# VectorE makes the low half of a weight unit two units ahead of its attention steps instead of three

## The chip, the core and the metric

The kernel runs on one NeuronCore of a Trainium2 chip. The metric is the device time of one execution in microseconds (us): the median of several runs, beside one profiled execution from which the trace was taken. In the trace PE is TensorE (matmuls), DVE is VectorE, ACT is ScalarE, POOL is GpSimd and SP is SyncE, which issues nearly all DMAs.

## The reference

Four transformer layers run one after the other on x of 256 rows by 1024 columns. They differ in their attention: differential attention (DA), neighbourhood attention on a 4 by 64 grid (NA), stick-breaking attention (SB) and forgetting attention (FX). Cut to its core, one layer is:

```python
hn = rmsnorm(h, norm_mix[i])
h = h + attention(hn @ w_qkv) @ w_o               # DA, NA, SB, FX in turn
h = h + (silu(hf @ w_gate) * (hf @ w_up)) @ w_down  # hf = rmsnorm(h), hidden width 2816
gate = sigmoid(rmsnorm(h) @ w_ple_gate)
h = h + gate * (p[i] @ w_ple_proj)
```

In SB attention the weight of a key is a sigmoid of its score times the running product of one minus that sigmoid over the keys between it and the query. That is a scan over the keys, which VectorE does.

## The kernel before

All matmuls are done in three parts for precision: an operand is split in a high half and a low half, and hi x hi, hi x lo and lo x hi are added in PSUM. The weights are cut into 432 units of 512 KB, 108 a layer, in the order in which PE uses them. In each layer `s` counts them from 0: 24 units for q, k and v (`s` 0 to 23; four head groups `j`, six units each, of which four are q and k and two are v), 8 for the output projection (`U_WO` = 24), 64 for the feed-forward network (`U_GU0` = 32 to 95), 2 and 2 for the rest of it and the side projection, and 8 for the gate.

Each unit goes through a ring of `RING` = 6 slots in three buffers:

- SP loads it into `raw`, L508, once the low half of the unit six before it is made (only then is its slot of `raw` free). `turn_p` and `turn_planes` put DMA transposes of attention weights and of hidden activations between these loads.
- ACT makes the high half `whi`, L830, in its slot `s` for unit `s + AHEAD`, four units ahead, once the matmuls of the unit six before it are done.
- DVE makes the low half `wlo` (the weight minus its high half), L1138 and L1140, in its slot `s` for unit `s + LO_AHEAD`, three units ahead.
- PE waits for `wlo` of a unit (`ready(u)`) and does its 12 matmuls of 512 columns, or 24 of 256.

Every engine's order is written out by hand. In slot `s` DVE first does the attention steps that the table `DVE_STEPS` puts there, then one low half, then the steps marked to come behind it. So a low half waits in DVE's queue for the attention steps of its slot. In the SB layer these are, for head group `j`: in slot `6j+4` the scaling of q and k by the norm (L1407), in slot `6j+6` the evacuation of v (L1336) for odd `j` and the two score tiles (L1224), and in slot `6j+8` both tiles of the scan with its product and its byte planes (L1273, L1276, L1255). The planes go through a DMA transpose (L554), and ACT joins them again (L946).

The feed-forward network is a loop over bodies of six units: four of gate and up, two of down. In a body DVE does in slot 3 the low half of the hidden activation (L1570), and in slot 4 the four gate products (L1415, L1420) and the planes (L1429); ACT does in slot 3 the join of the transposed planes (L1072, L1076), and in slot 4 two sigmoids (L979). The planes are transposed by the two DMAs of `turn_planes` (L592), which SP issues behind the load of the body's second unit.

`DVE_LEAD` says by how many units SP's `turn_p` trails the units it is loading: the transposes of slot `s` stand ahead of the load of unit `s + DVE_LEAD`, and that load waits for the low half that DVE makes in slot `s`.

Of the kernel before, what the change touches and what calls it, by code (L numbers as in the profile page):

```python
# [41 lines left out]
LAYERS = 4  # L42
# [7 lines left out]
RING = 6  # L50
AHEAD = RING - 2
# [23 lines left out]
def landed(u):  # L75

    return 32 * (u // RING + (u % RING > 1))
LO_AHEAD = AHEAD - 1

U_QKV = 0  # L80
QK_UNITS, V_UNITS = KB // 2, KB // 4
# [4 lines left out]
U_GU0 = U_WO + KB  # L86
# [4 lines left out]
UNITS = U_GATE + KB  # L91
# [122 lines left out]


P_TURN = count([(L, j, t) for L in range(LAYERS) for j in range(HG) for t in range(T) if by_dma(L, j)])
DVE_LEAD = 9


RS_SLOT = 6  # L220
# [91 lines left out]
def build(nc, a, out):  # L312
    ctx = ExitStack()
    with ctx:
# [186 lines left out]
        @block.sync  # L501
        def _(sp):
            def load(u, parts, turns=0):

                if not isinstance(turns, int) or u >= RING:
                    sp.wait_ge(lo_done, turns * 6 + splits(u - RING))
                for dst, src, n in parts:
                    sp.dma_start(dst, src).then_inc(weights_in[u % RING], 16 * n)  # L508

            def rows(w, kb, c0, c1):  # L510
                return w[kb * P:(kb + 1) * P, c0:c1]

            def load_x(n):

                k0, k1 = X_PARTS[n]
                if n == 0:
                    sp.dma_start(aT_gain[:, 6 * S:T * 1024 + GAIN_ROWS], a["head"]).then_inc(x_t_in[n], 16)
                    return
                sp.dma_start(x_block(k0, k1), a["x_t"][:, k0:k1, :]).then_inc(x_t_in[n], 16)

            def load_misc(n):

                if n == 0:
                    sp.dma_start(lam_in[:, :, :].rearrange("p i c -> p (i c)"), a["lams"].to_broadcast([P, 4 * 64]))\
                        .then_inc(lam_loaded, 16)
                elif n == 7:
                    sp.dma_start(wf[:, :, :],
                                 a["shared_w_kvf_2"][:, 2 * D:2 * D + 16].rearrange("(k p) c -> p k c", p=P))\
                        .then_inc(misc_in, 16)
                    sp.dma_start(bf[:, :], a["shared_b_f_2"].rearrange("(a p) -> a p", a=1).to_broadcast([P, 16]))\  # L530
                        .then_inc(misc_in, 16)
                elif n == 8:
                    sp.dma_start(fin_gain[:, :], a["norm_final"].rearrange("(a p) -> a p", a=1).to_broadcast([P, D]))\
                        .then_inc(misc_in, 16)

            def gu_parts(L, u, b, c0):
                gate, up, at = gate_up(L)
                dst = raw[:, u % RING, :].rearrange("p (k s c) -> p s k c", k=2, s=2)
                parts = []
                for sx, (w, off) in enumerate(((gate, 0), (up, at))):  # L540
                    src = w[2 * b * P:(2 * b + 2) * P, bass.ds(c0 + off, GC_COLS)]
                    parts.append((dst[:, sx], src.rearrange("(k p) c -> p k c", p=P), 1))
                return parts

            def turn_p(L, s):

                for name, j in steps(DVE_STEPS, L, s):
                    if name.startswith("planes" if L == L_NA else "post") and by_dma(L, j):
                        t = int(name[-1])
                        n = P_TURN[(L, j, t)]  # L550
                        sp.wait_ge(p_planes, n)
                        if n > T:
                            sp.wait_ge(p_joined, n - T)
                        sp.dma_start_transpose(p_target(L, t).rearrange("p (b s) -> p b s", s=P), p_source(L, j, t))\  # L554
                            .then_inc(p_turned[t], 16)

            for L in range(LAYERS):
                base = UNITS * L
                v_w = v_cols[L]
                for s in range(U_QKV, U_WO):  # L560
                    u, j, b = base + s, s // GROUP_UNITS, s % GROUP_UNITS
                    turn_p(L, s - DVE_LEAD)
                    if u < len(X_PARTS):
                        load_x(u)
                    if L == 0 and u > RING:
                        load_misc(u - RING - 1)
                    if u < 2:
                        for k in range(2):
                            sp.dma_start(raw[:, u, 512 * k:512 * k + 512], a["qk"][0, 0, b, :, 512 * k:512 * k + 512])\
                                .then_inc(part_in[2 * b + k], 16)  # L570
                    elif b < QK_UNITS:
                        load(u, [(raw[:, u % RING, :], a["qk"][L, j, b], 2)])
                    else:
                        w, at = v_w
                        kb, c = 2 * (b - QK_UNITS) + V_UNITS * 2 * (j % 2), at + j // 2 * 512
                        load(u, [(raw[:, u % RING, :].rearrange("p (k c) -> p k c", k=2),
                                  w[kb * P:(kb + 2) * P, c:c + 512].rearrange("(k p) c -> p k c", p=P), 2)])
                    if u in ROWS_BEHIND:
                        t = ROWS_BEHIND[u]
                        sp.dma_start(h[:, t, :], a["x"][0, t * P:(t + 1) * P, :]).then_inc(x_in[t], 16)  # L580
                for kb in range(KB):
                    u = base + U_WO + kb
                    turn_p(L, U_WO + kb - DVE_LEAD)
                    load(u, [(raw[:, u % RING, :], rows(wo_w[L], kb, 0, D), 2)])
                for b in range(4):
                    u = base + U_GU0 + b
                    load(u, gu_parts(L, u, b, 0))
                def turn_planes():


                    for t in range(T):
                        sp.dma_start_transpose(planes_t.rearrange("p h k s -> p (h k) s")[:, :, t * P:(t + 1) * P],  # L592
                                               planes[:, t].rearrange("p h c -> p (h c)")).then_inc(planes_turned, 16)

                def ffn_body(i, turned):

                    for b in range(4):
                        u = base + U_FFN + b
                        load(u, gu_parts(L, u, b, i * GC_COLS + GC_COLS), i)
                        if b == turned:  # L600
                            turn_planes()
                    for b in range(2):
                        u = base + U_FFN + 4 + b
                        src = down_w[L].rearrange("(g k p) c -> g k p c", k=2, p=P)[bass.ds(i, 1), b]
                        load(u, [(raw[:, u % RING, :], src.rearrange("g p c -> p (g c)"), 2)], i)

                ffn_body(0, None)
                ffn_body(1, None)
                with sp.Fori(2, NG - 1) as i:
                    ffn_body(i, 1)  # L610

                def proj_parts(u, half):
                    dst = raw[:, u % RING, :].rearrange("p (k c) -> p k c", k=2)
                    return [(dst, proj_w[L][:, half * 512:half * 512 + 512].rearrange("(k p) c -> p k c", p=P), 2)]

                for b in range(2):
                    u = base + U_DOWN_LAST + b
                    load(u, [(raw[:, u % RING, :], rows(down_w[L], 2 * (NG - 1) + b, 0, D), 2)])
                turn_planes()
                for b in range(2):  # L620
                    u = base + U_PROJ + b
                    load(u, proj_parts(u, b))
                for kb in range(KB):
                    u = base + U_GATE + kb
                    load(u, [(raw[:, u % RING, :], rows(pgate_w[L], kb, 0, D), 2)])

            for q in range(4):
                hf, t = halves(q)
                sp.wait_ge(bank_out[q], outs(q, LAYERS, 0))
                sp.dma_start(out[0, t * P:(t + 1) * P, hf * 512:hf * 512 + 512],  # L630
                             h[:, t, hf * 512:hf * 512 + 512]).then_inc(out_stored, 16)
            sp.wait_ge(out_stored, 64)
# [491 lines left out]
        def _(dve):  # L1124
# [26 lines left out]

            def split_ahead(L, s):
                u = UNITS * L + s + LO_AHEAD
                if u < LAYERS * UNITS:
                    split(u, unit_parts(u // UNITS, u % UNITS))

            def lo_half(label, lo, hi, src, e, turns=0, per=0):
# [291 lines left out]
            for L in range(LAYERS):  # L1449
# [114 lines left out]
                def ffn_body(i, peeled, first=False):  # L1564
                    for b in range(6):
# [16 lines left out]
                        else:  # L1582
                            split(base + U_FFN + b + LO_AHEAD, unit_parts(L, U_FFN + b + LO_AHEAD), i)

# [474 lines left out]
```

## Time and profile before

| what | value |
|---|---|
| median of three runs | 1314.51 us (1313.9 to 1314.59) |
| the profiled execution's own time | 1316.3 us |
| its span, first to last instruction | 1314.5 us |
| mean granted TensorE clock | 0.999 |
| busy: PE, DVE, ACT, POOL | 99%, 73%, 64%, 10% |
| bytes moved by DMA | 255.28 MB, 194 GB/s in the mean |

A busy share is the time in which an engine had an instruction in work, over the span. Matmuls overlap in the trace, since the next one starts while the one before drains, so PE's starts say more than its durations.

### The profile page before, as it was taken

The page shows a single profiled execution, that of the slowest core. Times are in us where ns is not written, and L with a number is a line of the kernel's source. Part 1 is how long each engine was busy: PE and PEld are TensorE (multiplying, and loading weights), DVE is VectorE, ACT ScalarE, POOL GpSimd, SP SyncE. Part 2 cuts the span into 40 slices and gives each one's busy share as a digit, 9 for nine tenths or more (in the row PEclk, how much of TensorE's full clock was granted, in tenths as well). Part 3 has the DMA queues.
Part 4 walks back from the last instruction along what each step waited for, and adds up shares of the span by engine and source line. Part 5 has one row for each costly group of instructions (what it writes and reads, how often), then busy time and mean ns, then how long its engine had stood idle before and what let it go on. Part 6 is the DMA issues. An engine that isn't in the chain of part 4 may idle for free.

```text
span 1314.5 us, 20037 instructions
## 1 busy us (share of the span) xinstructions
PE 1300.8 (99%) x6642; PEld 1084.5 (83%) x6642; DVE 958.0 (73%) x1661; ACT 847.8 (64%) x1459; POOL 130.7 (10%) x179
## 2 busy tenths in 40 slices
PE   8999999999999999999999999999999999999998
PEld 7988888888887788888888888888887778888887
DVE  6887687666898766666699976666677887666664
ACT  7666666656777666665676666666578766666654
POOL 6031234410000000000010000000002210000000
PEclk9999999999999999999999999999999999999999
DMA  9444788876496566667647656666655535676671
GB/s 336 145 156 137 221 243 245 239 226 200 167 222 174 162 198 207 207 207 211 210 149 196 181 174 195 210 210 206 212 161 185 178 127 168 199 209 210 209 226 48
DMA packets 205056, 255.28 MB, mean 194 GB/s; under 512 B 72962, under 2 KB 163249, under 8 KB 204992
## 3 DMA queue, kind: packets, MB, share of 16 engines
q1 hardware_dynamic: 201984, 245.42, 60.8%
q0 software_dynamic: 2832, 8.49, 2.8%
q8 instruction: 37, 0.61, 0.2%
q10 hardware_dynamic: 176, 0.54, 0.1%
q14 instruction: 27, 0.22, 0.1%
HBM read 238.33 MB, written 1.13 MB: 182 GB/s over the span
## 4 chain that ended last, share of the span: by engine, by line
PE 92%; DVE 5%; ACT 1%; DMA 1%; issue 1%; SPq 1%; POOL 0%; DVEq 0%; ACTq 0%
PE acc L1618 14%; PE acc L1620 14%; PE acc L1619 14%; PE sc L1620 12%; PE sc L1619 12%; PE sc L1618 12%; PE turn L1779 3%; PE acc L1729 2%; PE acc L1730 2%; PE acc L1731 2%; PE turn L1881 1%; DVE wlo L1140 1%; DMA raw<-in_da_w_qkv 1%; PE sc L1832 1%; DVE z L1299 1%
## 5 line engine op out<-in xcount | busy, mean ns | idle before, releaser
L830 ACT ACTIVATE whi<-raw,aT_gain 128x512 fp32r<-128x512 f32 (+2 forms) x612 | 403.6, 719 | 79.1 <-PE sc L1620 53.4
L1140 DVE SCALAR_TENSOR_TENSOR wlo<-raw,aT_gain,whi 128x512 fp32r<-128x512 f32 (+2 forms) x612 | 431.0, 759 | 28.7 <-ACT whi L830 24.6
L1618 PE MATMUL sc<-whi,xhi 128*128 128x512 f32 x640 | 249.3, 390 | 0.0
L1620 PE MATMUL sc<-whi,xlo 128*128 128x512 f32 x640 | 249.0, 389 | 0.0
L1619 PE MATMUL sc<-wlo,xhi 128*128 128x512 f32 x640 | 249.0, 389 | 0.0
L1618 PE MATMUL acc<-whi,xhi 128*128 128x512 f32 x432 | 173.3, 401 | 1.8 <-DVE wlo L1140 1.4
L1620 PE MATMUL acc<-whi,xlo 128*128 128x512 f32 x432 | 168.5, 390 | 0.0
L1619 PE MATMUL acc<-wlo,xhi 128*128 128x512 f32 x432 | 168.5, 390 | 0.0
L830 ACT ACTIVATE whi<-raw 128x1024 fp32r<-128x1024 f32 x120 | 125.8, 1055 | 63.5 <-PE acc L1620 56.9
L1138 DVE TENSOR_TENSOR wlo<-raw,whi 128x1024 fp32r<-128x1024 f32 x120 | 145.5, 1244 | 0.0
L1619 PEld LDWEIGHTS sc<-wlo,xhi 128*128 128x128 f32 x640 | 120.1, 188 | 25.0
L1618 PEld LDWEIGHTS sc<-whi,xhi 128*128 128x128 f32 x640 | 120.1, 188 | 24.9
L1620 PEld LDWEIGHTS sc<-whi,xlo 128*128 128x128 f32 x640 | 120.1, 188 | 24.7
L1415 DVE SCALAR_TENSOR_TENSOR aT_gain<-sc,rstd,aT_gain 128x256 f32<-128x256 f32 x80 | 38.7, 484 | 114.7 <-ACT aT_gain L979 114.7
L979 ACT ACTIVATE aT_gain<-sc,rstd 128x256 f32<-128x256 f32 x80 | 38.0, 475 | 127.0 <-PE sc L1620 127.0
L1618 PE MATMUL acc<-whi,split_qg 128*128 128x512 f32 x288 | 112.4, 390 | 0.0
L1620 PE MATMUL acc<-whi,split_qg 128*128 128x512 f32 x288 | 112.1, 389 | 0.0
L1619 PE MATMUL acc<-wlo,split_qg 128*128 128x512 f32 x288 | 112.1, 389 | 0.0
L1618 PEld LDWEIGHTS acc<-whi,xhi 128*128 128x128 f32 x432 | 81.3, 188 | 19.0 <-DVE wlo L1140 1.9
L1620 PEld LDWEIGHTS acc<-whi,xlo 128*128 128x128 f32 x432 | 81.1, 188 | 17.4
L673 POOL TENSOR_SCALAR rstd<-ss 128x2 f32<-128x2 f32 x12 | 2.7, 222 | 917.3 <-ACT spare L853 917.3
L1619 PEld LDWEIGHTS acc<-wlo,xhi 128*128 128x128 f32 x432 | 81.4, 189 | 15.0
(213 smaller groups left out, 2069.6 us busy)
## 6 DMA issues: line engine op xcount, KB each, us to landing
raw<-in_ffn_w_gu SPq DMA_DIRECT2D x176, 256.0 KB
raw<-in_qk SPq DMA_DIRECT2D x62, 512.0 KB
raw<-in_ffn_w_gate SPq DMA_DIRECT2D x88, 256.0 KB
raw<-in_ffn_w_up SPq DMA_DIRECT2D x88, 256.0 KB
raw<-in_ffn_w_down SPq DMA_DIRECT2D x44, 512.0 KB
raw<-in_ffn_w_d SPq DMA_DIRECT2D x44, 512.0 KB
raw<-in_ple_w_gate SPq DMA_DIRECT2D x32, 512.0 KB
raw<-in_da_w_qkv SPq DMA_DIRECT2D x8, 512.0 KB
```

The lines of the kernel that those rows point to most:

```text
L830: ins = act.activation(whi[:, u % RING, c0:c1], raw[:, u % RING, c0:c1], ACT.Copy, scale=scale)
L979: act.activation(aT[:, 0, t * 256:t * 256 + 256], bank[:, 0:256], ACT.Sigmoid, scale=rs(L, 1, t))\
L1138: ins = dve.tensor_tensor(lo, w, hi.bitcast(F32), ALU.subtract)
L1140: ins = dve.scalar_tensor_tensor(out=lo, in0=w, scalar=gain[:, g:g + 1], in1=hi.bitcast(F32), op0=ALU.mult, op1=ALU.subtract)
L1415: dve.scalar_tensor_tensor(out=sg, in0=banks[t][:, 256:512], scalar=rs(L, 1, t), in1=sg, op0=ALU.mult, op1=ALU.mult).then_inc(gmid, 1)
L1618: pe.matmul(dst, xh, wh, start=first, stop=False)
L1619: pe.matmul(dst, xh, wl, start=False, stop=False)
L1620: return pe.matmul(dst, xl, wh, start=False, stop=last)
L1729: pe.matmul(dst, wh, xh, start=first and k == 0 and c == 0, stop=False)
L1730: pe.matmul(dst, wl, xh, start=False, stop=False)
L1731: ins = pe.matmul(dst, wh, xl, start=False, stop=last and k == 1 and c == 1)
L1779: ins = pe.transpose(tb[e % 2][0:cols, n * rows:(n + 1) * rows], src, ident[0:rows, 0:rows])
```

## The change

`LO_AHEAD` goes from 3 to 2: in slot `s` DVE makes the low half of unit `s + 2` where it made that of `s + 3`. `DVE_LEAD` becomes 8 where it was 9, so that the transposes of slot `s` still stand ahead of the load that waits for the low half of that slot. One more call of `turn_p` covers the first four units of the feed-forward network. The guard `2 < u` leaves out unit 2 of the first layer, whose low half is already made before the slots begin.

```diff
-LO_AHEAD = AHEAD - 1
+LO_AHEAD = AHEAD - 2
...
-DVE_LEAD = 9
+DVE_LEAD = RING + LO_AHEAD
...
                 for b in range(4):
                     u = base + U_GU0 + b
+                    turn_p(L, U_GU0 + b - DVE_LEAD)
                     load(u, gu_parts(L, u, b, 0))
...
             def split_ahead(L, s):
                 u = UNITS * L + s + LO_AHEAD
-                if u < LAYERS * UNITS:
+                if 2 < u < LAYERS * UNITS:
                     split(u, unit_parts(u // UNITS, u % UNITS))
```

## Rows read from the trace of the kernel before

**Rows 1.** The page: busy time, share of the span and instructions of each engine.

```profile
PE 1300.8 (99%) x6642; PEld 1084.5 (83%) x6642; DVE 958.0 (73%) x1661; ACT 847.8 (64%) x1459; POOL 130.7 (10%) x179
```

**Rows 2.** Waits of PE: who for whom, us in total, times, longest.

```profile
PE sc L1832 <- DVE split_qg L1349: 3.7, 2, 2.0
```

**Rows 3.** Windows: stretch, length, busy us (instructions) of PE, PEld, DVE, ACT, POOL, clock, DMA.

```profile
451.00:620.00 169.00, 169.00 (x753) 140.00 (x752) 113.20 (x177) 104.36 (x159) 0.89 (x2) 1.00 0.67 205
669.00:746.00 77.00, 76.83 (x531) 67.54 (x530) 73.93 (x123) 57.65 (x85) 4.06 (x7) 1.00 0.67 195
```

**Rows 4.** Timeline of DVE, SB attention: start us, duration us, instructions merged.

```profile
675.64 1.41 DVE L1140 SCALAR_TENSOR_TENSOR wlo<-raw,aT_gain,whi 128x512 fp32r<-128x512 f32 x2
...
685.72 1.36 DVE L1273 TENSOR_TENSOR_SCAN aT_gain<-aT_gain,zeros_sb 128x128 f32<-128x128 f32 x4
...
693.45 1.41 DVE L1140 SCALAR_TENSOR_TENSOR wlo<-raw,aT_gain,whi 128x512 fp32r<-128x512 f32 x2
...
699.62 1.40 DVE L1336 TENSOR_SCALAR qkv<-acc,rstd 128x512 f32<-128x512 f32 x2
...
713.62 1.41 DVE L1140 SCALAR_TENSOR_TENSOR wlo<-raw,aT_gain,whi 128x512 fp32r<-128x512 f32 x2
...
720.12 0.87 DVE L1224 SCALAR_TENSOR_TENSOR z<-sc,rs_scale,strict 128x256 f32<-128x256 f32 x2
...
732.73 1.41 DVE L1140 SCALAR_TENSOR_TENSOR wlo<-raw,aT_gain,whi 128x512 fp32r<-128x512 f32 x2
```

**Rows 5.** Timeline of PE, SB attention: first matmuls of v units, and of scores.

```profile
676.61 0.48 PE L1618 MATMUL acc<-whi,xhi 128*128 128x512 f32 x1
...
693.29 0.40 PE L1618 MATMUL acc<-whi,xhi 128*128 128x512 f32 x1
...
698.85 0.72 PE L1825 MATMUL sc<-fin_gain 64*128 64x128 f32 x8
...
713.61 0.40 PE L1618 MATMUL acc<-whi,xhi 128*128 128x512 f32 x1
...
719.16 0.72 PE L1825 MATMUL sc<-fin_gain 64*128 64x128 f32 x8
...
733.93 0.40 PE L1618 MATMUL acc<-whi,xhi 128*128 128x512 f32 x1
```

**Rows 6.** Timeline of one feed-forward body of the NA layer, in order of time.

```profile
530.44 1.34 ACT L830 ACTIVATE whi<-raw,aT_gain 128x512 fp32r<-128x512 f32 x2 [1.66 <-PE sc L1620]
...
531.68 1.39 ACT L1072 ACTIVATE z<-aT_gain 128x512 uint16<-128x512 uint16 x2
...
537.24 0.47 ACT L979 ACTIVATE aT_gain<-sc,rstd 128x256 f32<-128x256 f32 x1 [2.27 <-PE sc L1620]
...
537.75 0.48 DVE L1415 SCALAR_TENSOR_TENSOR aT_gain<-sc,rstd,aT_gain 128x256 f32<-128x256 f32 x1 [1.96 <-ACT aT_gain L979]
...
541.30 1.41 DVE L1140 SCALAR_TENSOR_TENSOR wlo<-raw,aT_gain,whi 128x512 fp32r<-128x512 f32 x2
...
543.84 0.39 PE L1618 MATMUL sc<-whi,xhi 128*128 128x512 f32 x1
```

**Rows 7.** DMAs: landing of the planes' transposes (L592); of 256 KB loads, count, KB, us.

```profile
DMA to landing us min/median/max: 2.5/3.1/5.1
raw<-in_qk SPq DMA_DIRECT2D x4, 256.0 KB, 4.2
```

**Rows 8.** Timeline of DVE: low halves of other shapes, in NA and in FX attention.

```profile
413.05 1.22 DVE L1138 TENSOR_TENSOR wlo<-raw,whi 128x1024 fp32r<-128x1024 f32 x1
...
1027.55 1.67 DVE L1140 SCALAR_TENSOR_TENSOR wlo<-raw,aT_gain,whi 128x256 fp32r<-128x256 f32 x4
...
1031.70 1.41 DVE L1140 SCALAR_TENSOR_TENSOR wlo<-raw,aT_gain,whi 128x512 fp32r<-128x512 f32 x2
```

**Rows 9.** Windows in NA attention, columns as in rows 3.

```profile
396.00:401.00 5.00, 5.00 (x40) 4.78 (x37) 5.00 (x21) 4.55 (x9) 0.00 (x0) 0.66 0.91 260
415.00:419.00 4.00, 2.84 (x13) 2.03 (x11) 4.00 (x8) 4.00 (x7) 0.00 (x0) 1.00 0.89 245
```

## The prediction, made before the changed kernel was run

> **What bounds the kernel now.** I read the page first. PE is busy 99% of the span and no other engine above 73% [rows 1], so a gain can only come out of the 13.7 us in which PE stands still, and a loss comes from any wait that PE does not have today. Next, PE's waits: the largest is for DVE's low half of the scores in NA attention, 3.7 us in two places [rows 2]. Then the windows, to see where DVE has room: in the feed-forward network of NA it is busy 113.2 of 169 us, in SB attention 73.9 of 77, with no idle time to take anything from [rows 3]. So I set DVE's times against PE's in these two stretches: for each unit, when its low half is ready and when PE's first matmul of it starts.
>
> **What the change moves.** It adds no arithmetic and no DMA. In every slot DVE still does its attention steps, one low half, and the steps behind it; only the unit of that low half is one earlier. So DVE's order is the same pattern, and a low half lands where that of the next unit stands in the trace of before. No attention step comes earlier by it: the one low half less that DVE has done is one less at the very start, where it waits for data anyway. The added call of `turn_p` covers slots 24 to 27, where head group 3 is at work, which has no transposes: nothing is issued. The guard `2 < u` drops only what would be done twice. Transposes and loads keep their order against DVE's slots; each load is released one low half later.
>
> **SB attention.** In slot `6j+8` DVE does the scan of both tiles: from the first scan at 685.72 to the low half at 693.45 it is 7.7 us with one low half behind all of it [rows 4]. Today that is SB unit 11; then it is unit 10. The four places, from the rows:
>
> - Unit 5: the pair at 675.64 ends at 677.05 [rows 4]; PE starts unit 5 at 676.61 [rows 5]. Late by 0.44. The scores of slot 6 come out of PE behind it, and DVE waits for those, so DVE is 0.44 later too.
> - Unit 10: the pair at 693.45 ends at 694.86, and PE starts at 693.29. Both are 0.44 later, so PE waits 1.57; PE is now 2.01 behind its old times.
> - Unit 16: DVE gets back in step on the way. In slot 12 its second evacuation of v, half way through the pair at 699.62 (700.32), needs PE's unit 11, whose end is the start of the scores at 698.85; with 2.01 that is 700.86. The second score tile then waits for PE in the same way. I take DVE 0.7 later there. The pair at 713.62 ends at 715.03 + 0.70 = 715.73; PE wants it at 713.61 + 2.01 = 715.62. Late by 0.11, and PE is 2.12 behind.
> - Unit 22: DVE's scores at 720.12 need PE's at 719.16 + 0.72 = 719.88, now 722.00, so DVE is 1.9 later. The pair at 732.73 ends at 734.14 + 1.9 = 736.04; PE wants it at 733.93 + 2.12 = 736.05. No wait to speak of.
>
> That is 2.1 us. A handoff takes 0.04 (ACT's sigmoid ends at 537.71, DVE starts at 537.75 [rows 6]), four of them about 0.2: **2.3 us**. Lower bound: only unit 10 waits, and the delay of unit 5 is swallowed, 1.6. Upper bound: DVE never gets back into step and each place costs its full difference, 0.44 + 1.57 + 1.42 + 0.21 and the handoffs, 3.8. I take the middle because the two places where DVE waits for PE are in the code and close in time by the rows.
>
> **NA and FX attention.** Where PE already waits on DVE, a step comes earlier or later by the difference of two low halves, since units differ in shape. In NA's second stall the 1024-wide low half (1.22) at 413.05 becomes a pair of 512 (1.41): +0.19. In FX a pair (1.41) and four quarters (1.67) change places ahead of three short waits [rows 8], once for the better and twice for the worse: +0.25 net. Bounds: -0.3 and +0.7, for both together. I take +0.45.
>
> **The feed-forward network.** This is the cover that the change spends. In a body the gate products wait for PE and ACT, and the pair behind them at 541.30 ends at 542.71; it will be that of the unit that PE starts at 543.84. Today that unit's pair is done before DVE's idle time ahead of the gate products begins, at 537.75 - 1.96 = 535.79 [rows 6]. So 1.13 us are left of 8.05: enough, and the 36 bodies are alike. What comes later is the load that the pair releases: SP issues it at about 542.8, 6.9 later than now. ACT wants that load a body after its high half at 530.44 [rows 6]; a body is 72 of the 753 matmuls in 169 us [rows 3], 16.2 us, so at 546.6. A load took 4.2 us [rows 7]: it lands at 547.0, late by 0.4. SP issues the next load, and the planes' transposes behind it, one pair (1.4) later than now, so the join on ACT, at 531.68, moves by up to 1.4. ACT then has 2.27 idle ahead of its sigmoid and DVE 1.96 ahead of its gate products [rows 6], and both of these are started by PE, not by the join. So 1.4 is hidden with 0.6 to spare, and the 1.13 is next. I count **0**; if the cover were gone by x us, it would cost up to 36x.
>
> **The sum.** 2.3 + 0.45 = 2.75 us. Against the profiled execution: its span goes from 1314.5 to 1317.25 and its own time from 1316.3 to 1319.05. That execution is 1.8 above the median shown, so for the median, 1314.51 + 2.75 = 1317.3.
>
> **Rivals.**
>
> *The clock falls after the new wait.* Behind the NA wait of 2.0 us the granted clock was 0.66 in the mean of the next 5 us, so a part of them at the half level, 1.2 GHz; around the other of the two, 1.7 us, it stayed at 1.00 [rows 2, 9]. The new wait of 1.6 is nearer to the one that cost nothing. If it falls, the stretch at 0.66 lost about 0.34 x 5 = 1.7 us of work: 1317.3 + 1.7 = 1319.0. The Trainium skill ("TensorE: Matmul & The Clock Gate", Part 1) says that the clock is halved by default and that activity releases it, with two levels only. By that rule a wait on PE can cost more than its own length; the first NA wait agrees, the second shows that it need not.
>
> *The feed-forward cover is too thin.* The transposes were seen to take up to 5.1 [rows 7]; with two loads ahead of them instead of one, 2 us more than now would eat 0.6 and then the 1.13. At 0.3 us a body: 36 x 0.3 = 11, 1328. Against it: the DMAs' busy share is 0.67 there [rows 3], so a third of each body is free to take up the shift.
>
> *No change.* If DVE reached the SB scans earlier, because an attention step there waits on something the change speeds up, units 5 and 10 would be in time: 1314.5 + 0.45 = 1315. Against it: 73.9 busy of 77.
>
> *Faster.* The two NA waits would shrink if DVE came to L1349 one low half earlier, by 1.2 to 1.4 each: -2.6 there, and the time is below 1314.5 from the point where that outweighs what SB loses; with SB at 1.6, 1313.5. Without any SB loss 1311.9. Against it: the same number of low halves stands ahead of L1349 as before.
>
> **How the numbers follow.** Chances: the forecast (SB costs 1.6 to 3.8, feed-forward intact, 1315.8 to 1319) 0.63; clock 0.12; feed-forward 0.08; no change 0.11; faster 0.06. Predicted is the likeliest, 1317.3. The range 1315.5 to 1320.3 holds the forecast with its bounds and the clock case; it leaves out the feed-forward case, most of faster and part of no change, about 0.2. About 0.2%, 2.6 us, is what a measurement can tell from no change. The forecast's own middle, 2.75, lies on that edge: of its 0.63 I give 0.33 to slower and 0.30 to the same. Slower: 0.33 + 0.12 + 0.08 = 0.53. Same: 0.30 + 0.11 + 0.01 = 0.42. Faster: 0.05.
>
> **What would show it.** In the profile after, PE's waits should have a new line, a v unit's first matmul (L1618) for DVE's low half (L1140), about 1.6 us once in SB and two or three smaller ones; NA's 3.7 becomes 3.9; the feed-forward windows keep PE busy throughout, and a low half there ends about 1.1 us ahead of PE. ACT's wait for DMAs (join and high halves) grows, PE's does not. The prediction is wrong if PE waits in every feed-forward body, if the SB wait is missing, or if the NA waits shrink.

## The result, and the profile after

| | before | after |
|---|---|---|
| median (8 executions each, run side by side) | 1314.46 us | 1319.61 us |
| lowest to highest | 1313.9 to 1316.95 | 1318.21 to 1321.37 |
| profiled execution: its time, its span | 1316.3, 1314.5 | 1320.42, 1318.6 |

The ratio is 1.0038 with a 95% interval of 1.0029 to 1.0047: the change makes the kernel slower by 0.38%. The forecast was 1317.3 with a range of 1315.5 to 1320.3, "slower" the likeliest of the three ways. So the sign and the range held, and the middle was 2.3 us short. The measured time also lies 0.6 us above 1319, the upper end that the forecast itself had; it is inside the range because of the room that the range left for the clock rival. Where those 2.3 us are is the main subject of what follows.

In the kernel after, lines from 587 on are one higher: L1140 is now L1141, L1618 is L1619.

First the page's busy times, which answer to [rows 1], and one of its costliest groups: DVE's low half of the hidden activation, with its idle time ahead. The last line is that idle time before the change (DVE's waits: us in total, times, longest).

```profile
PE 1302.1 (99%) x6642; PEld 1083.9 (82%) x6642; DVE 964.2 (73%) x1661; ACT 848.4 (64%) x1459; POOL 131.2 (10%) x179
...
L1571 DVE TENSOR_TENSOR split_qg<-z,split_qg 128x512 fp32r<-128x512 f32 x36 | 24.9, 693 | 158.9 <-ACT split_qg L1077 158.9
...
DVE split_qg L1570 <- ACT split_qg L1076: 83.1, 36, 3.2
```

The busy shares have not moved, as they should not when only an order changes. The idle time ahead of the hidden activation's low half is 158.9 us, 4.4 for each of 36 bodies; before it was 83.1. DVE has 27% to spare in the mean, so this need not cost anything, but it says that what comes in front of that step, the transposes and the join, comes later.

Next PE's waits in the kernel after (who for whom, us in total, times, longest), which answer to [rows 2].

```profile
PE sc L1833 <- DVE split_qg L1350: 3.9, 2, 2.0
PE acc L1619 <- DVE wlo L1141: 2.8, 3, 1.5
...
PE turn L1780 <- DVE z L1300: 1.1, 2, 0.7
PE acc L1619 <- DVE split_qg L1571: 0.8, 1, 0.8
```

The first line is the NA pair, 3.7 before. The second was 1.4, one wait at the kernel's start; now there are two more. The wait for L1300 is in FX and was 0.5. The last is new, and it is in the feed-forward network, where I had counted nothing.

PE's wait in the SB layer can be read from its timeline. Here are, before and after, its first matmul of the layer; then, after, those of the four v units where I expected a wait, which answer to [rows 5]; and, before and after, the first matmul of the FX layer.

```profile
661.17 0.48 PE L1618 MATMUL acc<-whi,xhi 128*128 128x512 f32 x1
...
661.84 0.48 PE L1619 MATMUL acc<-whi,xhi 128*128 128x512 f32 x1
...
677.78 0.50 PE L1619 MATMUL acc<-whi,xhi 128*128 128x512 f32 x1
...
696.16 0.50 PE L1619 MATMUL acc<-whi,xhi 128*128 128x512 f32 x1 [1.46 <-DVE wlo L1141]
...
716.95 0.50 PE L1619 MATMUL acc<-whi,xhi 128*128 128x512 f32 x1 [0.18 <-DVE wlo L1141]
...
737.54 0.50 PE L1619 MATMUL acc<-whi,xhi 128*128 128x512 f32 x1
...
979.73 0.48 PE L1618 MATMUL acc<-whi,xhi 128*128 128x512 f32 x1
...
983.50 0.48 PE L1619 MATMUL acc<-whi,xhi 128*128 128x512 f32 x1
```

Set against before, PE is 0.67 us late at the layer's first matmul (661.17 before), and then 1.17, 2.87, 3.34 and 3.61 at units 5, 10, 16 and 22 [rows 5]; it enters the FX layer 3.77 late (983.50 for 979.73). The SB layer costs 3.10. The timeline marks less than that as waiting, 1.46 and 0.18, because the last matmul's recorded end reaches into a short wait. PE's starts tell it all, and they agree with DVE's timeline: in each of these places a pair of low halves ends 0.05 to 0.06 us ahead of PE's start. The line at 701.96 is the second evacuation of v, which comes up again further down.

```profile
693.49 1.30 DVE L1256 COPY bias<-z 128x1024 uint16<-128x1024 uint16 x2
694.70 1.41 DVE L1141 SCALAR_TENSOR_TENSOR wlo<-raw,aT_gain,whi 128x512 fp32r<-128x512 f32 x2
...
701.96 0.75 DVE L1337 TENSOR_SCALAR qkv<-acc,rstd 128x512 f32<-128x512 f32 x1 [0.34 <-PE acc L1621]
...
715.48 1.41 DVE L1141 SCALAR_TENSOR_TENSOR wlo<-raw,aT_gain,whi 128x512 fp32r<-128x512 f32 x2
...
736.08 1.41 DVE L1141 SCALAR_TENSOR_TENSOR wlo<-raw,aT_gain,whi 128x512 fp32r<-128x512 f32 x2
```

694.70 + 1.41 = 696.11, and PE starts at 696.16; likewise 716.89 and 716.95, 737.49 and 737.54. In front of the first stand the copies of the planes, back to back with it (693.49 + 1.30): DVE does not stand still.

Then the feed-forward body in which PE waits, the first looped one of the first layer, on ACT, DVE and PE.

```profile
160.57 1.41 ACT L1073 ACTIVATE z<-aT_gain 128x512 uint16<-128x512 uint16 x2 [4.40 <-DMA aT_gain<-aT_gain]
162.01 0.63 ACT L1077 ACTIVATE split_qg<-z 128x512 fp32r<-128x512 f32 x1
162.67 0.69 DVE L1571 TENSOR_TENSOR split_qg<-z,split_qg 128x512 fp32r<-128x512 f32 x1 [4.93 <-ACT split_qg L1077]
163.49 0.49 PE L1619 MATMUL acc<-whi,split_qg 128*128 128x512 f32 x1 [0.82 <-DVE split_qg L1571]
```

ACT stood 4.40 us for a DMA, the planes' transposes, and PE waits for what comes out of them. A view of the line that issues these transposes, with who waited for it and the time from issue to landing (answers to the first row of [rows 7]), and behind it who waited for that line before the change:

```profile
L593 SPq DMA_TRANSPOSE aT_gain<-aT_gain x72: 1202/1242/1427, 153.3 to 1264.7; - x72
...
  ACT z L1073: 89.3, 36
...
DMA to landing us min/median/max: 3.5/4.4/6.4
...
  ACT z L1072: 1.1, 2
```

All 36 joins now wait for their transposes, 89.3 us together (before: two, 1.1 us), and a transpose takes 4.4 us to land where it took 3.1. PE waits in one body only: before, the low half of the hidden activation ended 3.2 to 4.2 us ahead of the first matmul that uses it, in all 36 bodies; after, it is 0.6 to 2.1 us in 35 of them, and in this one PE stands and waits.

Last the windows around the two NA waits, columns as in [rows 3], the clock third from the end; they answer to [rows 9].

```profile
397.00:402.00 5.00, 5.00 (x48) 4.87 (x45) 5.00 (x21) 4.70 (x10) 0.00 (x0) 1.00 0.67 216
415.00:419.50 4.50, 2.66 (x22) 2.06 (x22) 4.50 (x8) 4.50 (x6) 0.00 (x0) 1.00 0.89 213
419.50:424.50 5.00, 5.00 (x26) 4.04 (x23) 5.00 (x20) 4.12 (x8) 0.00 (x0) 0.66 0.74 230
...
695.00:700.00 5.00, 3.84 (x17) 3.16 (x18) 5.00 (x10) 2.96 (x6) 0.00 (x0) 1.00 0.80 154
```

The stretch with a granted clock of 0.66 now follows the second wait (1.84 us) and not the first (2.03). Behind the new SB wait, in the last row, the clock stays at 1.00.

### The profile page after: what moved, and what is told of

The parts are those of the page before. It is cut to its first block and busy times, and to the rows that moved or that the text cites. A ratio compares the mean times of both kernels' runs of the same rounds, so it can differ in the third digit from the quotient of the medians.

```text
span 1318.6 us, 20037 instructions
## 1 busy us (share of the span) xinstructions
PE 1302.1 (99%) x6642; PEld 1083.9 (82%) x6642; DVE 964.2 (73%) x1661; ACT 848.4 (64%) x1459; POOL 131.2 (10%) x179
## 3 DMA queue, kind: packets, MB, share of 16 engines
HBM read 238.33 MB, written 1.13 MB: 182 GB/s over the span
## 5 line engine op out<-in xcount | busy, mean ns | idle before, releaser
L1141 DVE SCALAR_TENSOR_TENSOR wlo<-raw,aT_gain,whi 128x512 fp32r<-128x512 f32 (+2 forms) x612 | 438.0, 777 | 14.5 <-ACT whi L831 10.4
L1619 PE MATMUL sc<-whi,xhi 128*128 128x512 f32 x640 | 249.3, 390 | 0.0
L1619 PE MATMUL acc<-whi,xhi 128*128 128x512 f32 x432 | 173.7, 402 | 3.3 <-DVE wlo L1141 2.8
L1571 DVE TENSOR_TENSOR split_qg<-z,split_qg 128x512 fp32r<-128x512 f32 x36 | 24.9, 693 | 158.9 <-ACT split_qg L1077 158.9
L1619 PEld LDWEIGHTS sc<-whi,xhi 128*128 128x128 f32 x640 | 120.2, 188 | 24.7
L1619 PE MATMUL acc<-whi,split_qg 128*128 128x512 f32 x288 | 112.5, 391 | 0.8 <-DVE split_qg L1571 0.8
L1073 ACT ACTIVATE z<-aT_gain 128x512 uint16<-128x512 uint16 x72 | 50.7, 771 | 89.3 <-DMA aT_gain<-aT_gain 89.3
L674 POOL TENSOR_SCALAR rstd<-ss 128x2 f32<-128x2 f32 x12 | 8.9, 740 | 913.0 <-ACT spare L854 913.0
L1619 PEld LDWEIGHTS acc<-whi,xhi 128*128 128x128 f32 x432 | 81.2, 188 | 21.8 <-DVE wlo L1141 4.5
```

What stands on the lines that cost most here:

```text
L674: link(pool.tensor_scalar(dst, src, 1.0 / width, eps, ALU.mult, ALU.add))
L1073: ins = act.activation(joined_g.bitcast(U16).rearrange("p (c h) -> p c h", h=2)[:, :, 1 - h], planes_t[:, 1 - h].rearrange("p k s -> p (k ...
L1141: ins = dve.scalar_tensor_tensor(out=lo, in0=w, scalar=gain[:, g:g + 1], in1=hi.bitcast(F32), op0=ALU.mult, op1=ALU.subtract)
L1571: dve.tensor_tensor(glo, joined_g.rearrange("p (k s) -> p k s", k=2), ghi.bitcast(F32), ALU.subtract).then_inc(g_lo, 1)
L1619: pe.matmul(dst, xh, wh, start=first, stop=False)
```

## The experiments

The theory after reading the two traces: the loss is DVE's order, and most of it lies in the SB layer, where the low half that is needed first stands behind the scans. Rivals: the loads, released one low half later everywhere, are what is late; and the clock. The time of before varies too, so each median stands beside that of before from executions on the same chip. A second number matters: the mean granted clock of the span. In before it tells the executions apart that lost time to a stretch at the half level: they have 0.998 or 0.999 and the others 1.000. In other kernels 0.999 alone does not tell, since it also stands in some of their shortest executions (four of nine of e5_na_behind). Of the 27 executions of before beside e1, e2, e3 and e5 (median 1315.37), the 10 with 1.000 lie at 1314.16 in the mean, the 17 others, with 0.998 and 0.999, at 1315.66. Of after, the four with 0.999 to 1.000 lie at 1318.49, the four with 0.997 to 0.998 at 1320.76. Beside the other experiments 15 of 33 and 10 of 27 executions of before are of the longer kind. Those with 1.000 lie at 1314.16, 1314.10 and 1314.21 in the three groups, so the groups can be compared with each other; the medians of before differ only by how many long executions are among them.

### The third layer alone, from both sides

e1_sb_three is after with the SB attention three ahead; e2_sb_two is before with it two ahead. In both, one slot ahead of the stretch and one behind it do the change of step.

```diff
 # e1_sb_three, against after (e2_sb_two is the mirror image, against before)
             def split_ahead(L, s):
-                u = UNITS * L + s + LO_AHEAD
-                if 2 < u < LAYERS * UNITS:
-                    split(u, unit_parts(u // UNITS, u % UNITS))
+                at = UNITS * L + s
+                more = 1 if UNITS * L_SB - 3 <= at < UNITS * L_SB + U_GU0 else 0
+                less = 1 if UNITS * L_SB - 3 < at <= UNITS * L_SB + U_GU0 else 0
+                for u in range(at + LO_AHEAD + less, at + LO_AHEAD + more + 1):
+                    if 2 < u < LAYERS * UNITS:
+                        split(u, unit_parts(u // UNITS, u % UNITS))
...
-                    turn_p(L, s - DVE_LEAD)
+                    turn_p(L, s - DVE_LEAD - (L == L_SB))
```

> The kernel after, but with VectorE three units ahead in the attention stretch of the third layer alone (one extra low half three slots before the layer starts, one slot without one at its first feed-forward unit); two ahead everywhere else, and the queue that loads follows it. Theory (most of the loss is the third layer's, where a low half that is two ahead falls behind the long vector steps): the third layer's five waits go, 3.1 us of the 4.1 between the profiles come back; the median falls from 1319.6 to about 1316.5, and about 1 us above before is left. Rival (the loss is spread, because every load is released one low half later in each of the four layers and the loads come late): one stretch of four gives back a quarter, about 1 us, and the time is 1318.5.

> The kernel before, with VectorE two units ahead in the attention stretch of the third layer alone (no low half in its first slot, two in its first feed-forward slot); three ahead everywhere else. Theory: the waits of the third layer come as they stand in the kernel after, 1.70 us at unit 10 and 0.3 to 0.4 us at units 3, 5, 16 and 22; 3.1 us slower than before, about 1317.6. Rival (spread loss): about 1 us slower, 1315.5. If the two edits, this and the one that gives the third layer three, do not add up to the whole, the rest is outside that stretch.

Measured: e1_sb_three 1317.57 (before 1315.37; ratio 1.002, 1.0011 to 1.0029), e2_sb_two 1317.13 (1.0017, 1.0008 to 1.0026). The medians mix executions with and without a slow stretch, so I compare those at a mean clock of 1.000: nine of e2_sb_two lie at 1317.18, 3.0 above before's 1314.16; the one of e1_sb_three lies at 1315.27, 1.1 above before and 3.2 under after's 1318.49. Parts and whole add up: 3.0 + 1.1 = 4.1, and the whole is 4.3. The 1.1 hangs on a single execution; the 3.0 does not. The rival's quarter, 1 us, is out. PE's first waits in e1_sb_three's profile show the same, and what is left:

```profile
PE sc L1836 <- DVE split_qg L1353: 3.9, 2, 2.0
...
PE acc L1622 <- DVE wlo L1141: 1.1, 1, 1.1
```

The two SB waits are gone from the last line; the NA pair stays at 3.9. In this execution the clock fell behind both NA waits (windows of the same profile):

```profile
397.00:401.00 4.00, 4.00 (x27) 4.00 (x27) 4.00 (x14) 4.00 (x10) 0.00 (x0) 0.74 0.67 253
...
420.00:424.00 4.00, 4.00 (x21) 3.22 (x20) 4.00 (x19) 3.29 (x6) 0.00 (x0) 0.63 0.80 267
```

That fits its median, 2.3 us above its one execution at 1.000: seven of its eleven show 0.997.

### The two NA waits, and the clock behind them

e5_na_behind takes before and changes nothing of the lead; it only moves two low halves, in slots 16 and 22 of NA, behind the low halves of queries and keys for which PE waits. e7_after_na is the same edit on after. e5_again is the first once more.

```diff
-                    split_ahead(L, s)
+                    if not (L == L_NA and s in (16, 22)):
+                        if L == L_NA and s in (17, 23):
+                            split_ahead(L, s - 1)
+                        split_ahead(L, s)
```

> The kernel before, three ahead, with the low half of slots 16 and 22 of the second layer put behind the low halves of queries and keys (first in slots 17 and 23) instead of ahead of them. Theory (those two waits of 2.03 and 1.65 us are VectorE's order, and the stretch at half the clock follows them): each low half that is moved takes 1.33 us out of the wait, so 0.7 and 0.3 us stay, and the clock does not fall; 2.6 us faster, 3.8 with the stretch at half the clock gone too: 1310.7 to 1312. Rival (the scores that follow on VectorE are behind the same work either way, and TensorE waits for them a little later): the wait turns up again at the units behind the scores, and the time stays within 0.5 us of 1314.5.

> The kernel after with the second layer's edit of e5_na_behind (the low halves of slots 16 and 22 behind the low halves of queries and keys). Theory (stretches at half the clock follow the two waits of the second layer and are what spreads the times of the kernel after from 1318.2 to 1321.4; the rest of the loss is VectorE's order in the third and fourth layer): 1.33 us out of each of the two waits, no stretch at half the clock in any execution, a spread below 0.5 us, and 3.6 to 4.4 us above e5_na_behind (third layer 3.1, fourth 0.4, first feed-forward body 0 to 0.8): 1315.1 to 1316.0. Rival (the half clock comes from the third layer's new wait of 1.70 us): the spread stays, some executions 1.3 us or more above the others.

> The kernel e5_na_behind once more, unchanged, so that the two others and the kernels of the call before have it on the same chip: 1311.6 within 0.3 us, spread below 0.5 us, about 2.5 us under the fastest executions of the kernel before.

Measured: e5_na_behind 1311.6 (1311.49 to 1311.71 in nine executions; before 1315.37; ratio 0.9973, 0.9963 to 0.9983) and, again, 1311.74 (1311.49 to 1313.26; ratio 0.9981, 0.9972 to 0.999). It is faster than both kernels. Of e5_again's profile, PE's wait for the scores' low halves, and the windows behind the two places:

```profile
PE sc L1835 <- DVE split_qg L1349: 1.2, 2, 0.7
```

```profile
396.00:401.00 5.00, 5.00 (x43) 4.87 (x42) 5.00 (x20) 4.79 (x10) 0.00 (x0) 1.00 0.66 214
...
417.00:422.00 5.00, 5.00 (x24) 3.98 (x22) 5.00 (x20) 4.20 (x8) 0.00 (x0) 1.00 0.87 240
```

The pair fell from 3.7 to 1.2 and the clock stays at its full level. e7_after_na came to 1315.9 (1315.19 to 1316.46; before 1314.59; ratio 1.0009, 1.0 to 1.0018), 4.3 above e5_na_behind and in the interval expected. Of the 20 executions of e5_na_behind and e5_again, 18 lie between 1311.49 and 1311.95, and two 1.2 and 1.5 us higher; of the 27 of before, 17 lie 1.5 us above the other ten. In the profiled executions no window behind the two places is below the full clock. e7_after_na has the new SB wait and none of its eleven executions shows less than 0.999. So the slow stretches of both kernels follow the NA waits, and not the new SB wait. One part of the expectation failed: e7_after_na's spread is 1.3 us, not under 0.5. It falls in two bunches, 1315.2 to 1315.4 (four) and 1315.8 to 1316.5 (seven), with 0.999 and 1.000 in both. The next pair of edits found why.

### The planes' transposes

The edit puts the planes' transposes one load earlier in SP's queue: e3_turn_early on after, e10_na_turn_early on e7_after_na.

```diff
                 with sp.Fori(2, NG - 1) as i:
-                    ffn_body(i, 1)
+                    ffn_body(i, 0)
...
                 for b in range(2):
                     u = base + U_DOWN_LAST + b
                     load(u, ...)
-                turn_planes()
+                    if b == 0:
+                        turn_planes()
```

> The kernel after, with the two DMA transposes of the gated planes put behind the first load of a feed-forward body instead of the second (in the last body too), so that they wait for the low half of slot 4 of the body two before, as they do in the kernel before. Theory (the wait of 0.82 us in the first looped body of the first layer comes from transposes that are issued 0.9 us later): that wait goes, VectorE's idle time ahead of the gate's low half falls from 158.9 us back towards 83, and the time falls by about 1.0 us to 1318.6. Rival (the wait there is noise of the first loads, which differ by 0.65 us between the two profiles): the idle time falls all the same, and the time stays within 0.3 us of 1319.6.

> e7_after_na (two ahead, the second layer's low halves moved) with the DMA transposes of the gated planes behind the first load of a feed-forward body, as in e3_turn_early. e7_after_na fell into two bunches, 1315.2 to 1315.4 and 1315.8 to 1316.5, and its profile, of the second bunch, has a wait of 0.7 us for the gate's low half in the first looped body. Theory (that wait is the transposes', which start behind one low half more and land at a time that differs between executions): no wait for the gate's low half, one bunch only, 1315.0 to 1315.3. Rival (the two bunches come from elsewhere): two bunches stay, the median is within 0.2 us of 1315.9.

e3_turn_early gave 1319.39 (before 1315.37; ratio 1.0032, 1.002 to 1.0043). Against after's 1319.61 that settles nothing: its seven executions spread over 3.3 us with the clock, and its two at a mean clock of 1.000 lie at 1317.9, 0.6 under after's. In its profile DVE's idle time ahead of the hidden activation's low half fell from 158.9 to 66.4 us, as expected, and PE had no wait for that low half; but neither had PE in the profile of e1_sb_three, in which the transposes are issued as in after. e10_na_turn_early, without the slow stretches, does settle it: 1315.22 (before 1314.38; ratio 1.0005, 0.9996 to 1.0014), ten of eleven executions within 1314.97 to 1315.44, the upper bunch gone. The view of the issuing line, of e7_after_na and then of e10_na_turn_early:

```profile
L593 SPq DMA_TRANSPOSE aT_gain<-aT_gain x72: 1202/1242/1657, 153.0 to 1260.5; - x72
  ACT z L1073: 86.2, 36
DMA to landing us min/median/max: 3.6/4.5/6.6
```

```profile
L593 SPq DMA_TRANSPOSE aT_gain<-aT_gain x72: 1203/1248/2921, 151.9 to 1259.5; - x72
  ACT z L1074: 1.5, 1
DMA to landing us min/median/max: 2.5/3.1/5.7
```

One place in the queue takes 36 waits of ACT away. Of the 36 only the first body's ever reached PE in these profiles, and in some executions that one did not either: hence the two bunches, 0.8 us apart in the mean; the medians of the two kernels differ by 0.7.

### The loads alone

e6_late_loads takes e5_na_behind, with DVE's order three ahead, and gives it after's load queue: each load waits for one low half more. e11_late_loads_turn_early adds the edit of the transposes.

```diff
-                    sp.wait_ge(lo_done, turns * 6 + splits(u - RING))
+                    sp.wait_ge(lo_done, turns * 6 + splits(u - RING + 1))
...
-DVE_LEAD = 9
+DVE_LEAD = 8
```

> e5_na_behind (three ahead) with the load queue of the kernel after alone: every load waits for one low half more than its buffer needs, so that it starts when it starts in the kernel after, and the transposes of the attention's planes stand one load earlier in the queue. VectorE's order is that of e5_na_behind. Theory (the loads have room, only the low halves have none): within 0.5 us of e5_na_behind, 1311.5. Rival (the late loads are the loss): 2 us or more slower, 1313.5 to 1315.5, with TensorE's waits at units 10, 16 and 22 of the third layer.

> e6_late_loads with the same edit (the planes' transposes behind the first load of a body). e6_late_loads came to 1313.1 in the median where 1311.5 was expected, with 0.9 us lost in the first looped body of the first layer and 1.0 at the end of that layer in its profile. Theory (most of what the late loads cost is the gated planes' transposes): 0.5 to 1 us of it goes, 1312.1 to 1312.6, and the rest is the wait at the layer's end. Rival (it is the loads of weights themselves): no change, 1313.1.

Measured: 1313.06 (1311.73 to 1314.67; before 1314.59; ratio 0.9987, 0.9978 to 0.9996) and 1312.34 (1311.54 to 1313.41; before 1314.38; ratio 0.9982, 0.9973 to 0.9991), against 1311.6 and 1311.74 of e5_na_behind. So I was wrong that the loads have all the room they need: late loads alone cost about 1.4 us, and 0.7 of it is the transposes. But the rival is wrong about the place. In e6_late_loads's profile PE runs from 332 us to the end, through the whole SB layer, without losing 0.12 us anywhere against e5_na_behind: it is 2.07 us late at the end of the first layer and 2.12 late at SB's unit 10, here in e5_na_behind and in e6_late_loads.

```profile
688.47 0.40 PE L1621 MATMUL acc<-whi,xhi 128*128 128x512 f32 x1
...
690.59 0.40 PE L1621 MATMUL acc<-whi,xhi 128*128 128x512 f32 x1
```

PE's waits in it that are not in e5_na_behind, apart from those of the kernel's start, which differ from execution to execution:

```profile
PE turn L1782 <- DVE h L1186: 0.9, 1, 0.9
...
PE acc L1621 <- DVE split_qg L1573: 0.4, 1, 0.4
```

The second is the first looped body of the first layer. The first is at the end of that layer, where ACT waited for a load before it came to the gate:

```profile
329.18 2.60 ACT L830 ACTIVATE whi<-raw,aT_gain 128x512 fp32r<-128x512 f32 x4 [4.16 <-DMA raw<-in_qk]
```

It is there in the profile of e11_late_loads_turn_early too, where PE waits 0.4 us. The profile of after has no wait of PE at that place, so this second price of late loads came and went; how often after pays it was not measured.

### The low half ahead of the scans

If the SB waits are the place of the low half in the slot, the lead can stay at two and the low half can be moved instead. e4_lo_ahead_of_scan is e7_after_na with the low half first in slots 8, 14 and 20 of SB.

```diff
+                    early = L == L_SB and s in (8, 14, 20)
+                    if early:
+                        split_ahead(L, s)
                     for name, j in steps(DVE_STEPS, L, s):
                         attention(L, name, j)
-                    if not (L == L_NA and s in (16, 22)):
+                    if not (L == L_NA and s in (16, 22) or early):
```

> e7_after_na with one edit more: in slots 8, 14 and 20 of the third layer, where VectorE makes the exponentials' scans, the slot's low half stands ahead of the scans and not behind them. Two units ahead everywhere, as in the kernel after. Theory (the waits at units 10, 16 and 22 are the low half's place behind some 10 us of vector steps, and nothing is late but the low half): those waits go, 1.82 + 0.34 + 0.39 = 2.55 us, 1312.6 to 1313.4, 1.0 to 1.9 us above e5_na_behind. Rival (the loads are what is late, the vector steps only hide it): the low half waits for its high half or its load in those slots, and TensorE's wait stays over 1 us. Second rival (the scans, 1.3 us later, become late themselves): TensorE waits for the transposed weights of the attention behind them instead, and less than half comes back.

Measured: 1314.35 (1313.55 to 1316.13; before 1314.59; ratio 0.9999, 0.999 to 1.0008), 1.55 under e7_after_na and not 2.55. Two of its executions, with a mean clock of 1.000 and 0.999, lie 1.4 to 2.6 us above the nine others; what they lost is not known. The waits at units 10, 16 and 22 are gone, and the low half found its high half ready; so neither the loads nor the high halves were late. PE has no new wait for the transposed weights either, so the second rival is out. But the next unit's low half takes the place (DVE and PE of this kernel):

```profile
690.72 0.35 DVE L1549 TENSOR_TENSOR wfg<-wf,aT_gain 128x64 f32<-128x64 f32 x2
690.99 1.41 DVE L1141 SCALAR_TENSOR_TENSOR wlo<-raw,aT_gain,whi 128x512 fp32r<-128x512 f32 x2
```

```profile
692.45 0.50 PE L1625 MATMUL acc<-whi,xhi 128*128 128x512 f32 x1 [0.31 <-DVE wlo L1141]
```

Unit 11's pair ends at 692.40 and PE starts at 692.45. By PE's starts against e7_after_na, units 10, 16 and 22 give back 1.7, 0.4 and 0.2 us, and units 11 and 17 take 0.6 and 0.1 of it again. With one more low half ahead of the scans, the one behind them is the next unit's, and at two units of lead it is late as well. The order within the slot moves a part of the wait; three units of lead removed it (e1_sb_three).

### One step too many

e9_na_planes_behind tried to take the rest of the NA waits from e5_na_behind, by moving the split of the softmax planes behind the same step.

```diff
                     for name, j in steps(DVE_STEPS, L, s):
-                        attention(L, name, j)
+                        if not (L == L_NA and s in (16, 22) and name == "planes1"):
+                            attention(L, name, j)
...
                         if L == L_NA and s in (17, 23):
+                            attention(L, "planes1", (s - 11) // GROUP_UNITS)
                             split_ahead(L, s - 1)
                         split_ahead(L, s)
+                        if L == L_NA and s in (17, 23):
+                            dve.wait_ge(p_planes, P_TURN[(L, (s - 11) // GROUP_UNITS, 1)])
```

> e5_na_behind with the split of the softmax planes of slots 16 and 22 of the second layer also moved behind the low halves of queries and keys (two copies, 1.28 us), ahead of the low half that was moved there; VectorE waits at the slot's end until the copies are written. Theory (what is left of the two waits, 0.7 and 0.5 us, is VectorE's order as well): both waits go, 1.2 us faster than e5_na_behind, 1310.4. Rival (the planes' transposes by DMA start 1.7 us later and come too late for the products behind them): no gain or slower, with a wait of ScalarE's join.

Measured: 1313.23 (1312.95 to 1314.2; before 1314.59; ratio 0.9989, 0.998 to 0.9998), 1.6 slower than e5_na_behind. The rival was right that nothing is gained, and about the first of the two places. PE's waits, ACT's join, and PE at the second place:

```profile
PE acc L1625 <- DVE qkv L1332: 0.8, 1, 0.8
PE acc L1625 <- DVE wlo L1149: 0.8, 1, 0.8
...
PE turn L1888 <- ACT bias L946: 0.6, 1, 0.6
PE sc L1839 <- DVE split_qg L1349: 0.6, 1, 0.6
```

```profile
397.90 2.59 ACT L946 ACTIVATE bias<-aT_gain 128x1024 uint16<-128x1024 uint16 x2 [1.59 <-DMA aT_gain<-bias]
...
418.78 0.50 PE L1625 MATMUL acc<-whi,ohi 128*128 128x512 f32 x1 [0.82 <-DVE qkv L1332]
```

The planes feed a DMA, a join and the product behind it. With the planes 1.8 us later, the join waits 1.59 for the DMA and PE 0.6 for the join. By PE's starts against e5_again, the first place gains 0.7 us at the scores and gives it back at that join. The second place loses more, and PE waits there for DVE and not for a join: its scores still wait 0.6, and then PE waits for DVE's evacuation of v (L1332, the last line) and for the normalised weights (L1299), 1.4 us together, because DVE's own steps come later. DVE stands 0.38 us for ACT ahead of L1349 there, a time in which it did the copies before. A low half has units of lead to give away; these copies have none.

## Why the prediction was right, and where it was short

The forecast's main mechanism, waits for DVE's low halves in SB and small shifts in NA and FX, is what the chip showed. Between the shorter executions of both kernels the change costs 4.2 us (1318.49 in four of after, 1314.26 in six of the eight of before beside them), inside the 1.3 to 4.5 that the forecast's bounds add up to. Of the 5.15 us between the medians, the runs give: SB's order 3.0 (e2_sb_two against before at full clock), NA and FX together 0.5 (e10_na_turn_early is 3.48 above e5_again, less the 3.0), the planes' transposes 0.7 (e7_after_na less e10_na_turn_early), and the rest, about 0.9, executions with more slow stretches (after's median is 1.1 above its executions at full clock, before's about 0.2). The last two the forecast had at nothing. That the median stays inside the range is in part luck: the upper end was there for a clock that falls behind the SB wait, and it fell behind the NA waits. Step by step:

- *SB attention*, forecast 2.3, bounds 1.6 to 3.8: measured 3.0 to 3.1. The places were right, the size short. From PE's starts, the stretches up to units 5, 10, 16 and 22 cost 0.50, 1.70, 0.47 and 0.27, and 0.16 came behind them; forecast were 0.44, 1.57, 0.11 and about 0, and 0.2 for handoffs. Of the 0.50, 0.13 came at unit 3, which I had not listed. The step that fell short is "DVE gets back in step on the way". DVE does wait for PE there, 0.34 us at the second evacuation of v, as I had said. But counted from the layer's start, which is 0.67 late, PE is 2.3 us late at that place and not 2.01, and the pair of unit 16 (715.48, against 713.62 in [rows 4]) comes 1.19 later and not 0.7; the pair of unit 22 (736.08, against 732.73) comes 2.68 later and not 1.9.
- *NA and FX*, forecast 0.45: 0.5. NA's second wait went from 1.65 to 1.84, the +0.19 of the two shapes, and FX gave 0.34 (PE enters FX 3.77 late and leaves its attention 4.11 late).
- *The feed-forward network*, forecast 0: 0.7 in one body, nothing in the 35 others. The low half's cover is as predicted: in the NA layer's body of [rows 6], the pair at 541.97 ends at 543.38 and PE starts at 544.51, 1.13 ahead. What failed is "1.4 is hidden with 0.6 to spare". The transposes do not only start 1.4 later; behind a second load they also land 1.3 later (4.4 for 3.1), and DVE's idle time ahead of the hidden activation's low half grew by 75.8 / 36 = 2.1 us a body. I had looked for room in the idle time of ACT and DVE; the path that counts runs from the transposes over the join and the low half of the hidden activation to PE, and there the change took some 2.5 of 3.9 us in most bodies and all of it in the first looped one, which cost 0.82. Why that body has less room than the others was not measured. The rival "cover too thin" had the right transfers (up to 5.1 seen, now 6.4) but paid in every body; it was one.
- *The clock*. The rival said that it falls behind the new SB wait; there it stayed at 1.00. It falls behind the NA waits, in both kernels. I had read from [rows 9] that the second wait costs nothing, but one profile shows one execution. Behind the second wait the clock fell in the profiled executions of the three kernels in which that wait is 1.84 (after, e1_sb_three, e3_turn_early) and not in the two in which it is 1.65 (before, e2_sb_two). That 0.19 us is what makes the difference is argued, not shown: no run changed the second wait alone by so little, and the share of long executions also moves where the NA waits are the same (17 of 27 of before, 2 of 11 of e2_sb_two beside them).
- *Faster*, forecast 0.05: its mechanism, a step ahead of NA's L1349 less, was not in the change, as argued. It is worth what it was priced at (2.6): e5_na_behind gained that and a slow stretch.

## What to carry to other kernels

A lead in units has to cover the longest block of other work that the engine does between two of its steps. Here that block, 7.7 us of scans and the low half of 1.4 behind them, is 9.1 us, and a unit takes PE about 3.3 us in that stretch (units 5 to 10 start 16.68 us apart in [rows 5]). As an estimate, three units give 10.0 us and cover it, and two give 6.7 and do not; moving the step within the slot shifted a part of the shortfall to the next unit. Before shortening a lead, list what its release starts: loads released one step later cost nothing in the SB layer, but a transpose behind them in the same queue cost 0.7 us, and one load at the end of the first layer came late in two of the profiles. And look at the waits that are there already: two low halves moved in the kernel before were worth 2.6 to 3.8 us, with nothing given back, while moving the copies ahead of them as well lost 1.6.

## What the runs showed of the hardware

- A stretch in which the clock falls to the half level behind a wait of 1.84 or 2.03 us comes in some executions and not in others, with the same program. Of before, 17 of 27, 15 of 33 and 10 of 27 executions, in three groups, show a lower mean clock and lie about 1.5 us above the rest. With waits of 0.7 and 0.5 us in the same places two of 20 executions lay 1.2 and 1.5 us above the others. Most of a spread of 0.2% between executions that do the same work went away with two waits.
- A DMA transpose of the planes lands 3.1 us after issue behind one load of 512 KB in its queue and 4.4 behind two (e10_na_turn_early and e7_after_na: 3.1 and 4.5; e11_late_loads_turn_early and e6_late_loads: 3.2 and 4.5). The edit also changes the time of issue, so that it is the second load which makes it longer is argued.
